# Moving 32 more tokens from the dense experts to gathered experts in a hybrid decoder block

## The diff under test

The first 32 of the 640 tokens of pass two leave the dense matmuls, whose width becomes 608 (two halves of 304). Their picks are gathered in 32 row blocks of their own for `u_rows` and 32 for `v_rows`: one block holds 4 picks of each of the 32 tokens, in four groups of 32 partitions. Their normalised activations are turned to token rows and copied four times, one below the other (`atok[3]`), their indices and gates are laid out the same way (`s_idx_x`, `s_gate`), and their sums come back through matmuls with the identity's columns that add the four groups. Ranks of these 32 tokens are still taken with the first dense chunk. That chunk's one-hot gate work has 12 quarters in place of 16, starting from quarter 4. The rate in the mixers of pass two rises from 32 to 34 tenths a tile. The diff, cut to its core:

```diff
+NX = 32
+XR = P // NX
+NB = NS + 1
+TD = TDN - NX
+HDD = TD // 2
+M0 = NX // 8
-NBLK = TDN // TB
+NBLK = TD // TB
-QUARTERS = [1 + q * (SPAN - 1) // 16 for q in range(16)]
+QUARTERS = [[1 + (q - first) * (SPAN - 1) // (16 - first) if q >= first else -1 for q in range(16)]
+            for first in (M0, 0, 0, 0, 0)]
-UDOTS = NS * P
+UDOTS = NS * P + NX
 DOTS = 2 * UDOTS
-DENSE = PARTS[1]
+DENSE = ((0, NX, HDD), (HALF, NX + HDD, HDD))
     if tile < 2 * S1:
-        return 32
+        return 34
...
+def last_row(t):
+    return min(UDOTS + P * (t + 1), DOTS)
-ENDS = [min(step for step in range(-1, V_STEPS) if b_rows(step) >= UDOTS + P * (t + 1)) for t in range(NS)]
+ENDS = [min(step for step in range(-1, V_STEPS) if b_rows(step) >= last_row(t)) for t in range(NB)]
-TURNS = [DC * ((ENDS[t] + 2 + DC) // DC) for t in range(NS - 1)] + [V_STEPS - 3]
+TURNS = [DC * ((ENDS[t] + 2 + DC) // DC) for t in range(NB - 1)] + [V_STEPS - 3]
...
         def _(pool):
+                if k == NS * P:
+                    pool.wait_ge(idx_ready, NB)
-                                        bass.IndirectOffsetOnAxis(ap=s_idx[:, t, n:n + 1], axis=0)) \
+                                        bass.IndirectOffsetOnAxis(ap=s_idx[:, t, n:n + 1] if t < NS else s_idx_x[:, n:n + 1], axis=0)) \
...
         def _(pe):
+            def turned_again(c):
+                pe.wait_ge(row_made, 3 * DC + c + 1)
+                pe.transpose(scr[1][:, c * P:(c + 1) * P], rowb[1][:, c % 4, 0:P], ident[:, :]).then_inc(row_turned, 1)
...
             def turn_back(t):
                 for c in range(DC):
-                    last = pe.transpose(main[turn_item(t) % 2][:, c * P:(c + 1) * P], out0[:, c * P:(c + 1) * P],
-                                        ident[:, :])
+                    if t < NS:
+                        last = pe.transpose(main[turn_item(t) % 2][:, c * P:(c + 1) * P], out0[:, c * P:(c + 1) * P],
+                                            ident[:, :])
+                    else:
+                        for r in range(XR):
+                            last = pe.matmul(main[turn_item(t) % 2][:, c * NX:(c + 1) * NX],
+                                             out0[:, c * P:(c + 1) * P], ident[:, r * NX:(r + 1) * NX],
+                                             start=r == 0, stop=r == XR - 1)
...
-                                last = pe.matmul(slot[:, half * HALF:half * HALF + HD],
+                                last = pe.matmul(slot[:, half * HALF:half * HALF + HDD],
                                                  v_tile(vt, n)[:, col:col + P],
-                                                 ht[u][:, k, half * HD:(half + 1) * HD],
+                                                 ht[u][:, k, half * HDD:(half + 1) * HDD],
...
         def _(act):
+                if ps:
+                    act.wait_ge(row_turned, 2 * DC)
+                    for r in range(XR):
+                        act.copy(atok[3][r * NX:(r + 1) * NX, :], scr[1][0:NX, :]).then_inc(atok_saved, 1)
...
         def _(dve):
+            for r in range(XR):
+                to, of = slice(r * NX, (r + 1) * NX), slice(r * NX, (r + 1) * NX)
+                steps.mark(dve.scalar_tensor_tensor(s_idx_x[to, :], picked[0:NX, 0, of], float(NKEYS),
+                                                    picked[0:NX, 1, of], ALU.mult, ALU.add))
+                steps.mark(dve.tensor_copy(s_gate[to, NS * P:UDOTS], picked[0:NX, 2, of]))
+            settled()
+            dve.sem_inc(idx_ready, 1)
...
             for j in range(ND):
-                for q in range(16):
+                first = M0 if j == 0 else 0
+                each = -(-8 * PH // (PICK_FROM - first))
+                for q in range(first, 16):
...
-                    for _ in range(5):
+                    for _ in range(each):
                         next(parts, None)
...
-act_d = nc.dram_tensor("act_d", (FIRST_H, P, TDN), F32, kind="Internal").ap()
+act_d = nc.dram_tensor("act_d", (FIRST_H, P, TD), F32, kind="Internal").ap()
```

More of the change, by code:

```diff
@@ L172, in tile_of @@
 def tile_of(m):
-    return LEAD + SPAN * (m // 16) + QUARTERS[m % 16]
+    return LEAD + SPAN * (m // 16) + QUARTERS[m // 16][m % 16]
 def row_homes():
@@ L377, in build @@
         s_ix = lay("s_ix", [P, NS, PH, 3 * TOPK], U32)
-        lay = region(set2 + 61 * 1024)
-        s_gate = lay("s_gate", [P, NS, P], F32)
-        s_dot = lay("s_dot", [P, NS, P], F32)
+        lay = region(set2 + 64 * 1024 - 8 * UDOTS)
+        s_gate = lay("s_gate", [P, UDOTS], F32)
+        s_dot = lay("s_dot", [P, UDOTS], F32)
         lay = region(set2 + 30 * 1024)
@@ L387, in build @@
         s_v16 = lay("s_v16", [P, 2, TOPK], F32)
-        atok.append(nc.alloc_sbuf_tensor_at("atok2", [P, D], F32, offset=tmp0 + 4 * K4))
+        atok.append(nc.alloc_sbuf_tensor_at("atok2", [P, D], F32, offset=tmp0 + 4 * K4 - 4 * NX))
+        s_idx_x = nc.alloc_sbuf_tensor_at("s_idx_x", [P, NX], U32, offset=tmp0 + 5 * K4 - 4 * NX)
+        atok.append(nc.alloc_sbuf_tensor_at("atok3", [P, D], F32, offset=set2 + 44 * 1024))
         lay = region(set1 + 40 * 1024)
@@ L417, in build @@
         oh = nc.alloc_sbuf_tensor_at("oh", [P, DC, P], F32, offset=set2 + 40 * 1024)
-        actb = nc.alloc_sbuf_tensor_at("actb", [P, 2, TDN], F32, offset=set2 + 56 * 1024)
+        actb = nc.alloc_sbuf_tensor_at("actb", [P, 2, TD], F32, offset=set2 + 56 * 1024)
         v_hi, v_lo, h_hi, h_lo, h32 = [], [], [], [], []
@@ L423, in build @@
             lay = region(at)
-            h_hi.append(lay(f"h_hi{u}", [P, EG, TDN], F32R))
-            h_lo.append(lay(f"h_lo{u}", [P, EG, TDN], F32R))
-            h32.append(nc.alloc_sbuf_tensor_at(f"h32_{u}", [P, EG, TDN], F32, offset=at + 20 * 1024))
+            h_hi.append(lay(f"h_hi{u}", [P, EG, TD], F32R))
+            h_lo.append(lay(f"h_lo{u}", [P, EG, TD], F32R))
+            h32.append(nc.alloc_sbuf_tensor_at(f"h32_{u}", [P, EG, TD], F32, offset=at + 4 * EG * TD))
             lay = region(at + 40 * 1024)
@@ L771, in _, with tile_mm @@
         def _(pe):
-            def tile_mm(tile, use, s, rhs_hi, rhs_lo, ready=None, norm=None, amid=None, parts=FULL):
+            def tile_mm(tile, use, s, rhs_hi, rhs_lo, ready=None, norm=None, amid=None, before=None, parts=FULL):
                 pe.wait_ge(tile_split, tile + 1)
@@ L776, in tile_mm @@
                 for c in range(DC):
+                    if before is not None:
+                        before(c)
                     if ready is not None:
@@ L819, in _ @@
                 pe.sem_inc(q, 1)
-            pe.sem_inc(gates_drained, 2)
-            pe.sem_inc(gates_filled, 2)
+            pe.sem_inc(gates_drained, 2 + 2 * M0)
+            pe.sem_inc(gates_filled, 2 + 2 * M0)
             pe.sem_inc(b_filled, 8)
@@ L892, in key_scores, with turned_ahead @@
                 last.then_inc(scr_filled, 1)
+            def turned_again(c):
+                pe.wait_ge(row_made, 3 * DC + c + 1)
+                pe.transpose(scr[1][:, c * P:(c + 1) * P], rowb[1][:, c % 4, 0:P], ident[:, :]).then_inc(row_turned, 1)
+            def turned_ahead(c):
+                if c + 1 < DC:
+                    turned_again(c + 1)
             def queries(h, ps, first=False):
                 pair = S1 * ps + Q_PAIR + h
-                tile_mm(2 * pair, pair, 0, mix_hi[ps], mix_lo[ps], norm=1 + 2 * ps if first else None, parts=PARTS[ps])
+                if first:
+                    turned_again(0)
+                tile_mm(2 * pair, pair, 0, mix_hi[ps], mix_lo[ps], norm=1 + 2 * ps if first else None,
+                        before=turned_ahead if first else None, parts=PARTS[ps])
                 if not first:
@@ L899, in queries @@
                 tile_mm(2 * pair + 1, pair, 1, mix_hi[ps], mix_lo[ps], parts=PARTS[ps])
+                if first:
+                    pe.wait_ge(atok_saved, NS + XR)
                 key_scores(h, 0, ps)
@@ L1032, in block @@
                     expert_tile(A_PAIR + LEAD // 2 + SPAN // 2 * j + k // 2, k % 2)
-                    if k in QUARTERS:
-                        q = QUARTERS.index(k)
-                        quarter(16 * j + q, 2 * q, first=j if q == 0 else None)
+                    if k in QUARTERS[j]:
+                        q = QUARTERS[j].index(k)
+                        quarter(16 * j + q, 2 * q, first=j if q == (M0 if j == 0 else 0) else None)
             for j in range(ND):
@@ L1093, in _ @@
                 pe.wait_ge(main_drained[s], B_PAIR + 1)
[L1094 to L1101, removed]
+            for t in range(NB - 1):
+                groups(TURNS[t - 1] // DC if t else 0, TURNS[t] // DC, t)
+                turn_back(t)
+            groups(TURNS[NB - 2] // DC, NGRP - 1, NB - 1)
+            group(NGRP - 1, 1, NB - 1, TURNS[NB - 1] % DC)
+            pe.wait_ge(b_drained, V_STEPS + NB + 2)
             def ple_part(n):
@@ L1413, in gelu @@
                 act.activation(actb[:, s, :].rearrange("p (a t) -> p a t", a=2),
```

(77 more changed lines are left out.)

2 lines of the change are left out of this document (1 added, 1 removed).

## What the kernel has to compute

```python
def peer_ffn(a, w_q, k1, k2, u, v):
    q = (af @ w_q).reshape(t, PEER_HEADS, 2, PEER_HALF)          # 8 heads
    s1 = jnp.einsum('thd,hnd->thn', q[:, :, 0], k1)              # 128 keys
    s2 = jnp.einsum('thd,hnd->thn', q[:, :, 1], k2)              # 128 keys
    v1, i1 = lax.top_k(s1, 16)
    v2, i2 = lax.top_k(s2, 16)
    ...
    top_s, top_pos = lax.top_k(cand_s, PEER_TOPK)                # 16 of 256 pairs
    idx = jnp.take_along_axis(cand_i, top_pos, axis=-1)          # 8 * 16 = 128 picks a token
    gate = jax.nn.softmax(top_s, axis=-1)
    def block(args):
        ue = jnp.take(u, ib, axis=0)                             # u, v: 16384 x 1024
        act = jax.nn.gelu(jnp.einsum('td,ted->te', xb, ue))
        ve = jnp.take(v, ib, axis=0)
        return jnp.einsum('te,ted->td', gb * act, ve)
```

## Where the time went without the edit

| What | Before |
|---|---|
| time, median of 3 (us) | 3485.16 |
| lowest and highest (us) | 3483.19 to 3486.6 |
| span of the profiled execution (us) | 3483.0 |
| PE busy (us, share) | 3376.4 (97%) |
| DVE busy (us, share) | 2507.3 (72%) |
| POOL busy (us, share) | 2173.2 (62%) |
| ACT busy (us, share) | 1254.5 (36%) |
| moved by DMA (MB, mean GB/s) | 851.07, 244 |
| chain that ended last, PE / DVE / ACT | 85% / 10% / 2% |

### Its profile

One profiled execution on the slowest core, in us unless ns is written; L12 is line 12 of the kernel. 1 busy time (PEld: TensorE's weight loads), 2 busy tenths in 40 slices (PEclk: granted clock), 3 DMA queues, 4 the chain that ended last, 5 costly groups with the idle time before them and its releaser, 6 DMA issues.

```text
span 3483.0 us, 58436 instructions
## 1 busy us (share of the span) xinstructions
PE 3376.4 (97%) x22387; PEld 3324.1 (95%) x22387; DVE 2507.3 (72%) x4214; ACT 1254.5 (36%) x1979; POOL 2173.2 (62%) x1426
## 2 busy tenths in 40 slices
PE   8899999989999989999999999999999999999997
PEld 7899989989999989999999999999999999999986
DVE  5614467877786666998989999744667666667667
ACT  2210131132121233455655655653333333333342
POOL 6588775324778665666666665755565666565645
PEclk9999999999999999999999999999999999999998
DMA  4234432212899778888898988988989998989823
GB/s 160 83 122 125 138 118 74 63 51 72 300 314 315 264 250 278 281 308 311 312 325 307 336 304 295 326 291 286 344 310 333 333 316 291 321 317 332 292 72 103
DMA packets 324301, 851.07 MB, mean 244 GB/s; under 512 B 27664, under 2 KB 125456, under 8 KB 320784
## 3 DMA queue, kind: packets, MB, share of 16 engines
q0 software_dynamic: 110592, 402.70, 31.8%
q1 hardware_dynamic: 92160, 300.62, 26.4%
q10 hardware_dynamic: 121360, 145.25, 12.3%
HBM read 756.20 MB, written 92.27 MB: 244 GB/s over the span
## 4 chain that ended last, share of the span: by engine, by line
PE 85%; DVE 10%; ACT 2%; issue 1%; DMA 1%; POOL 0%; DVEq 0%; ACTq 0%
PE main L785 53%; PE main L1071 25%; PE scr L1009 4%; DVE rows L1833 1%; DVE scr L1840 1%; PE scr L890 1%; DVE res L2322 1%; PE scr L800 1%; PE main L1113 1%; DVE fg L2321 1%; DMA rows<-v_rows,s_idx 0%; DVE rowb L2325 0%; DVE a_lo L1865 0%; DVE hot L2124 0%; DVE eq L1778 0%
## 5 line engine op out<-in xcount | busy, mean ns | idle before, releaser
L661 POOL TENSOR_TENSOR w_lo<-raw,w_hi 128x1024 fp32r<-128x1024 f32 x206 | 534.2, 2593 | 395.9 <-ACT w_hi L1165 387.3
L785 PE MATMUL main<-mix_hi,w_hi 128*128 128x320 f32 (+1 forms) x2808 | 680.1, 316 | 16.0 <-DVE mix_lo L1664 6.8
L785 PE MATMUL main<-mix_hi,w_lo 128*128 128x320 f32 (+1 forms) x2808 | 669.4, 312 | 0.0
L785 PE MATMUL main<-mix_lo,w_hi 128*128 128x320 f32 (+1 forms) x2808 | 669.3, 312 | 0.0
L1840 DVE SCALAR_TENSOR_TENSOR scr<-rows,s_dot,scr 128x1024 f32<-128x1024 f32 x381 | 489.1, 1284 | 169.3 <-DMA rows<-v_rows,s_idx 139.7
L785 PEld LDWEIGHTS main<-mix_hi,w_hi 128*128 128x128 f32 x2808 | 474.6, 189 | 18.6 <-issue 7.4
L694 POOL DMA_INDIRECT rows<-u_rows,s_idx x384 | 395.7, 1031 | 141.0 <-issue 68.5
L1833 DVE CUSTOM_DVE_ANT_0 rows<-rows,scr 128x1024 f32<-128x1024 f32 x384 | 446.4, 1215 | 49.4 <-PE main L785 26.0
L785 PE MATMUL main<-a_hi,w_hi 128*128 128x320 f32 (+1 forms) x1728 | 463.8, 323 | 17.3 <-DVE a_lo L1865 7.7
L785 PEld LDWEIGHTS main<-mix_lo,w_hi 128*128 128x128 f32 x2808 | 477.5, 189 | 0.0
L785 PEld LDWEIGHTS main<-mix_hi,w_lo 128*128 128x128 f32 x2808 | 477.1, 189 | 0.0
(11 more groups left out here) (274 smaller groups left out, 5063.3 us busy)
## 6 DMA issues: line engine op xcount, KB each, us to landing
raw<-stream SPq DMA_DIRECT2D x480, 512.0 KB
gate_d<-gbuf ACTq DMA_DIRECT2D x20, 2048.0 KB, 9.6
act_d<-actb ACTq DMA_DIRECT2D x120, 320.0 KB
gate_in<-gate_d ACTq DMA_DIRECT2D x30, 1280.0 KB
h<-act_d SPq DMA_DIRECT2D x120, 320.0 KB, 15.0
rows<-u_rows,s_idx POOLq DMA_INDIRECT x384
rows<-v_rows,s_idx POOLq DMA_INDIRECT x384
score_d<-stage ACTq DMA_DIRECT2D x16, 320.0 KB
```

Of the source, the lines that this page charges most:

```text
L661: pool.tensor_tensor(w_lo[:, s, :], raw[:, s, :], w_hi[:, s, :].bitcast(F32), ALU.subtract) \
L785: last = pe.matmul(main[s][:, dst:dst + n], wt[:, s, c * P:(c + 1) * P], rows[:, c, src:src + n], start=(c == 0 and wt is w_hi and rows is ...
```

## A guess before measuring

The prediction took TensorE to bound the dense stages, with the second turning to DMA. Its terms, -33 + 25 - 12 + 4 + 3 = -13 us, gave 3472 us, range 3425 to 3512.

## Measured

The kernel needs nearly the same time, 0.21% more.

The kernel after the change takes 3491.66 us (median of 20 runs, 3486.81 to 3499.38), the kernel before 3485.21 us beside it (20 runs). The ratio is 1.0021 with a 95% interval of 1.0014 to 1.0028: a little slower.

What follows compares the result with a forecast made beforehand.

Steps and rivals of the forecast that it cites:

- 16 columns less give 41 us in each dense stage: Both dense stages: 16 columns off each of 12,288 matmuls, 6.7 ns apiece, could give 41 us per stage.
- The first dense stage keeps 33 us: First dense stage: tiles 4 to 5% shorter nearly saturate VectorE while it ranks, so 33 of 41 us are gained.
- The second stage turns from TensorE to the DMA engines: Second dense stage: 309 blocks instead of 258 make DMA the bound at about 95% use, some 885 us, 25 longer.
- bursts of DMA: Second dense stage: DMA bursts above its mean may absorb part of the excess, counted as 12 us.
- Late rows hold up VectorE, and then the weighing of the activations: Second dense stage, DMA-bound: late rows delay VectorE, then the weighing of activations; part of the 25 us loss.
- The strongest way to the other side: Second dense stage: DMA stays near 91%, stage takes 920 us, total about 3510 us; slower overall was given 0.29.
- The mixers lose 4 us to the higher rate and four copies: Mixers of pass two: 6% more rows per tile at DMA share 0.91, plus four small copies, lose 4 us.
- The fourth turn back: Fourth turn back of token sums: costs about 3 us.

## Looking back

### Why the prediction was wrong

The main cause of the outcome is that GpSimd issues the gathers of the second dense stage too late for the new steps, which are shorter and take more rows: three rows ahead, five gathers at a time, behind its two splits (the subtractions that make the low halves of two tiles of v). With the same blocks and bytes, issuing two of every five gathers ahead of the splits, and so with five rows of lead, brought the changed kernel from 3491.7 to 3435.5 us, and its second stage from 945 to 886 us. As changed, that stage took 31 us longer than before and ate the 32 us that the first dense stage had won; 10 us lost in the mixers made the total slightly slower.

*16 columns less give 41 us in each dense stage.* Right within 2 us. Where nothing held TensorE a matmul came every 140.0 ns against 146.4 before, 39 us over the 6,144 of a stage. In the first stage 32.0 us arrived, and 40.7 with the rate of row blocks in the mixers put back; in the second stage the reordered kernel gained 28.6 us on the kernel before.

*The first dense stage keeps 33 us, as VectorE saturates while it ranks.* The size, 32.0 us, was right by luck; the reason failed. VectorE was 97.2 of 100 us busy (1800 to 1900 us) and TensorE still 100. With the mixers' rate put back VectorE was as busy (97.1 of 100 us) and the stage gained 40.7 us, in a single execution; through which wait the rate cost the 8.7 us there was not isolated.

*The second stage turns from TensorE to the DMA engines, 840 us of DMA against 820 of matmuls, and loses 13 us net.* This is the step that failed: the stage lost 30.8 us (914.5 to 945.3). The forecast was 25 us of excess less 12 that bursts of DMA were to absorb. The 25 lies near what came, by luck, for its cause was another; for the 12 no run shows anything, and had they not been taken off, the sum would have stood at -1 us. The 17.8 us that this step missed and 6.1 in the mixers turn the forecast's -13 us into the +12.1 us of the profiled execution (+6.5 by the medians). The shares were taken over a window of 860 us, which the sum treated as the whole stage. In the reordered kernel the DMA engines were busy 0.95 of 886 us, that is 842 us, and TensorE 879 us: the engines carried all bytes, at 360 to 367 GB/s over 360 us in which TensorE was busy 358.5. The loss came from something that the forecast had in its hands and did not price: the gathers' lead. Three rows of lead were worth 10 us before the change and 8.0 us after it, against a landing time of 8.0 us; once a row was late, VectorE, ScalarE's cast, GpSimd's split and the next gathers formed a ring of 17.5 to 19.1 us for two steps that need 13.4. Three runs show that it is this and not full engines. The reordering is the first. Taking out 35 MB of gate loads, so that the engines fell to 0.81 busy, left the stage at 914 us; the load has a part in the loss, through the landing time (7.0 us in place of 8.0), and taking it out cured 31 of the 59 us that the reordering cured. And the kernel before, with its lead cut from three rows to two and nothing else changed, took 3608.5 us, 122 more, with the engines at 0.78 in its second stage.

The Trainium skill, Perfetto Trace Analysis, section Identifying the Most-Contended Engine, says to judge DMA by HBM utilization and not by occupancy, since with 16 engines occupancy misleads. The trace agrees in part: a share of 0.90 (314 GB/s) was read in the forecast as nearly full, and stretches with TensorE at its full rate later ran at 0.98 to 1.02 (349 to 368 GB/s). But share and rate fell together where TensorE was held up most (0.82, 291 GB/s), so that either told held from free.

*Late rows hold up VectorE, and then the weighing of the activations.* Right as a mechanism (166.5 us of waiting for rows, 89.0 before), for another reason than the one given.

*The strongest way to the other side, the DMA engines staying near 91% and the stage at 920 us.* The 920 us stood against 860, a loss of 60 us; the loss was 30.8. The share over the stage was 0.91 and the total slower, but the share was the result of the waiting and not its cause: with the gathers issued earlier it rose to 0.95.

*The mixers lose 4 us to the higher rate and four copies.* The direction was right, the term too small: 10.1 us, all of it the rate. With 32 tenths of a block a tile in place of 34 the first gelu came at 1375.0 us (1374.9 before, 1385.0 after). The DMA share that was cited for it did not move (0.90 and 0.91 over 900 to 1100 us); VectorE's busy time did (169.3 and 180.9 of 200 us). Only 2.3 us of that are row products; 9.3 us are seven small copies that last twice as long, two of which were seen to end with a split of GpSimd's beside them. What ties them was not tested.

*The fourth turn back, the matmuls that bring home the sums of the 32 tokens, costs 3 us.* Not measured by itself; the stretch behind the second stage grew by 3.2 us.

### What to carry to other kernels

A prefetch distance counted in buffers is a distance in time only at one rate. When a change shortens the step or adds transfers to it, work out lead rows times step time over rows a step, and set it against the landing time that the trace shows, as a guide: these are means. Look at what stands in front of the issue on its in-order engine: where that waits, through other engines, for the consumer of the transfer, a late transfer delays the next one, and the stage falls into a ring of waits that a mean DMA share will not show. To tell this from bandwidth, compare the DMA share where the stage is held up with that where it runs freely: a lower share where it is held up (0.82 here against 0.98 to 1.02) points to waiting, not bandwidth.

### What the runs showed of the hardware

One core moved up to 368 GB/s over windows of 120 us, and 346 GB/s over 886 us, of gathers, loads and small gate pieces together. The Trainium skill, DMA: Bandwidth & Descriptors, section Specifications, gives about 358 GB/s as a core's share of HBM and 435 GB/s as the ceiling of the fabric. The fastest windows (360 to 368 GB/s) lie above the first figure and below the second, in a kernel that runs on one core.

The gathers of 128 rows of 4 KB took GpSimd 0.94 us each to issue, and landed after a median of 7.0 us with the engines 0.81 busy (most of the gate loads left out), and 9.5 us in the reordered kernel with them 0.95 busy. That the kernel with the *longer* landing time is the faster one (3435.5 us against 3465.5 with the gate loads left out) shows that it was not the landing time by itself that cost.
